# Reordering the filler work of VectorE and ScalarE in the triangular inversion of a gated delta rule, and starting GpSimd's multiply earlier

### What does this kernel compute?

```python
def gated_delta_rule(q, k, v, g, beta):
    ...
    g = jnp.cumsum(to_chunks(g), axis=-1)
    decay = jnp.exp(jnp.where(incl, g[..., :, None] - g[..., None, :], -jnp.inf))
    kb = k * beta[..., None]
    lower = jnp.where(strict, jnp.einsum('nbhid,nbhjd->nbhij', kb, k) * decay, 0.0)
    rhs = jnp.concatenate([v * beta[..., None], kb * jnp.exp(g)[..., None]], axis=-1)
    sol = lax.linalg.triangular_solve(eye + lower, rhs, left_side=True, lower=True)
    u, w = sol[..., :DV], sol[..., DV:]
    attn = jnp.einsum('nbhid,nbhjd->nbhij', q, k) * decay
    q_dec = q * jnp.exp(g)[..., None]
    ...
    _, o = lax.scan(step, S0, (u, w, attn, q_dec, k_dec, g_last))
```

### Which lines change?

In the inversion, VectorE's filler work of the point "lower" moves from ahead of the inversion to behind the subtraction `rr` (semaphore `r1`). In each step y, VectorE's filler work of "u_sb" and "ug" moves from ahead of the decay products to behind `at`. ScalarE's exponential for `qd` moves ahead of its filler work of "u_sb" and "ug". GpSimd's multiply into `qd` no longer waits for `x8_sb`. TensorE's program is the same.

```diff
@@ VectorE, invert
                     dve.wait_ge(z["r_t"], n + 1)
                     dve.tensor_tensor(to(rr), one, of((4, 5)), ALU.subtract).then_inc(z["r1"], 1)
-                    side("a_sb")
+                    side("lower", "a_sb")
                     dve.wait_ge(z["x4"], n + 1)
@@ VectorE, meta tokens
                 last.then_inc(z["lower"], 1)
-                side("ug", "lower")
+                side("ug")
                 invert(0, m4, meta_of, meta_mask("ident_half"))
@@ VectorE, step y
                     dve.tensor_tensor(dt[:], ug[:], masks("cap_incl"), ALU.min).then_inc(z["caps"], 1)
-                    if y == 0:
-                        side("u_sb")
-                    side("ug")
                     dve.wait_ge(z["exps"], y + 2)
...
                     dve.tensor_tensor(at[:], kq[:, :, 0], dt[:], ALU.mult).then_inc(z["at_made"], 1)
-                    side("lower")
+                    if y == 0:
+                        side("u_sb")
+                    side("ug")
                     invert(y + 1, quarters, of_pair, ones8())
@@ ScalarE, step y
                     act.activation(dt[:], dt[:], ACT.Exp).then_inc(z["exps_t"], 1)
+                    act.activation(qd.rearrange("p a j n -> p a (j n)"), K.ps[:, 1:3, :], ACT.Exp).then_inc(z["exps_q"], 1)
                     if y == 0:
                         side("u_sb")
                     side("ug")
-                    act.activation(qd.rearrange("p a j n -> p a (j n)"), K.ps[:, 1:3, :], ACT.Exp).then_inc(z["exps_q"], 1)
                     invert(y + 1, by_bank, pair, flat_quads)
@@ GpSimd
                     pool.wait_ge(z["exps_q"], y + 1)
-                    pool.wait_ge(z["x8_sb"], y + 2)
                     q = S.qk[:, 0:HG, a:a + 2 * P].rearrange("p (j b) n -> p b j n", b=2)
                     pool.tensor_tensor(qd[:], qd[:], q, ALU.mult).then_inc(z["q_dec"], 1)
```

### What did one profiled run look like?

The page is one execution under the profiler, slowest core; times in us unless marked ns, Lnnn a source line. Parts: engine busy times, 40 slices in busy tenths (PEclk is TensorE's granted clock), DMA queues, the critical chain, the costliest instruction groups (busy, mean ns, idle before and its releaser), DMA issues. The chain is left out here.

```text
span 2158.9 us, 32356 instructions
## 1 busy us (share of the span) xinstructions
PE 2080.6 (96%) x13720; PEld 1673.7 (78%) x13720; DVE 1082.3 (50%) x1600; ACT 816.3 (38%) x1298; POOL 65.3 (3%) x65
## 2 busy tenths in 40 slices
PE   8989899999999899899999999999999899999999
PEld 6757668888888799667789977669786678888887
DVE  4444665777743266434355645435447444444422
ACT  4323554444432275212433532217336433233211
POOL 0011330000000000000000000000001000000000
PEclk9999899999999999999999989999999999999999
DMA  4331002222222322111223211033210232222222
GB/s 173 104 111 50 1 21 88 88 98 89 97 98 97 108 89 69 50 43 58 88 88 128 79 54 60 31 108 126 89 56 1 108 125 90 97 90 98 98 92 93
DMA packets 52719, 179.85 MB, mean 83 GB/s; under 512 B 6624, under 2 KB 11104, under 8 KB 51808
## 3 DMA queue, kind: packets, MB, share of 16 engines
q1 hardware_dynamic: 52576, 177.79, 24.0%
HBM read 166.17 MB, written 10.55 MB: 82 GB/s over the span
## 5 line engine op out<-in xcount | busy, mean ns | idle before, releaser
L280 PE MATMUL ps<-nx_hi,whi 128*128 128x512 f32 (+3 forms) x1696 | 575.1, 339 | 13.8 <-PEq L2216 7.1
L281 PE MATMUL ps<-nx_lo,whi 128*128 128x512 f32 (+3 forms) x1696 | 572.1, 337 | 0.0
L282 PE MATMUL ps<-nx_hi,wlo 128*128 128x512 f32 (+3 forms) x1696 | 571.0, 337 | 0.0
L266 ACT ACTIVATE whi<-raw 128x1024 fp32r<-128x1024 f32 x282 | 297.4, 1055 | 592.5 <-PE ps L282 537.2
L275 DVE TENSOR_TENSOR wlo<-raw,whi 128x1024 fp32r<-128x1024 f32 x282 | 344.5, 1222 | 272.9 <-ACT whi L266 272.6
L280 PEld LDWEIGHTS ps<-nx_hi,whi 128*128 128x128 f32 x1696 | 321.9, 190 | 57.8 <-issue 10.8
L281 PEld LDWEIGHTS ps<-nx_lo,whi 128*128 128x128 f32 x1696 | 321.9, 190 | 34.1
L282 PEld LDWEIGHTS ps<-nx_hi,wlo 128*128 128x128 f32 x1696 | 322.2, 190 | 33.5
L280 PE MATMUL ps<-mixer_out,whi 128*128 128x512 f32 x384 | 153.7, 400 | 5.8 <-PEq L2927 3.8
L282 PE MATMUL ps<-mixer_out,wlo 128*128 128x512 f32 x384 | 152.9, 398 | 0.0
L281 PE MATMUL ps<-mixer_out,whi 128*128 128x512 f32 x384 | 152.8, 398 | 0.0
(11 more groups left out here) (470 smaller groups left out, 2723.1 us busy)
## 6 DMA issues: line engine op xcount, KB each, us to landing
raw<-stream_dram SPq DMA_DIRECT2D x285, 512.0 KB, 3.4
arena<-keys_dram SPq DMA_DIRECT2D x1, 2112.0 KB, 9.0
h_sb<-x_dram SPq DMA_DIRECT2D x4, 512.0 KB, 6.9
mixer_floats<-cmp_w_k_dram SPq DMA_DIRECT2D x8, 256.0 KB, 4.0
mixer_floats<-cmp_w_v_dram SPq DMA_DIRECT2D x8, 256.0 KB, 4.3
h_dram<-h_sb SPq DMA_DIRECT2D x1, 2048.0 KB, 8.2
gate_dram<-arena SPq DMA_DIRECT2D x1, 2048.0 KB, 7.2
keys_dram<-h_sb SPq DMA_DIRECT2D x1, 2048.0 KB, 9.2
```

The source lines that it names most:

```text
L266: act.activation(K.whi[:, n % HL], K.raw[:, n % RAW], ACT.Copy).then_inc(K.s_hi, 1)
L280: pe.matmul(out, whi, xhi, start=start, stop=False, skip_group_check=skip)
L281: pe.matmul(out, whi, xlo, start=False, stop=False, skip_group_check=skip)
L282: return pe.matmul(out, wlo, xhi, start=False, stop=stop, skip_group_check=skip)
```

### How fast was the old version?

| what | value |
|---|---|
| time, median of three runs | 2160.14 us (2158.34 to 2161.01) |
| time of the profiled execution | 2161.01 us |
| its span | 2158.9 us |
| TensorE busy | 2080.6 us, 96% of the span |
| VectorE busy | 1082.3 us, 50% |
| ScalarE busy | 816.3 us, 38% |
| GpSimd busy | 65.3 us, 3% |
| filler matmuls L2147, all 720 | 298.2 us busy (three groups of 240) |
| TensorE waiting at L2303, the inversion's first transpose | 2.0 us in two waits |

### What did the forecast say?

TensorE was taken to bound both delta rule stages. The sum 2 x (1.75 + 0.55 + 2.36) = 9.3 us slower gave 2169.4 us; predicted was 2169.2, range 2163.8 to 2171.6, slower 0.83.

### Did it help?

Run time went up by 0.58%.

The changed kernel takes 2172.0 us (median of six runs, 2170.1 to 2174.9) against 2159.9 us for the kernel before (median of six, 2158.1 to 2162.6): 1.0058 times as long, 95% interval 1.0047 to 1.0070, so 12.2 us slower by the medians. The profiled execution of the changed kernel was the longest of them all: 2178.3 us, with a span of 2176.2 us.

A forecast was written before the change was run, and what follows sets the result against it.

The forecast's parts named there:

- The held product: GpSimd's 2.40 us multiply beside VectorE's mask product: L2482 held until GpSimd ends, near 905.15.
- The chain from it to TensorE: In y = 0 chunk 1's eviction ends near 907.6, transpose 1.75 us later; in y = 1 transpose 0.55 us late.
- The moved eviction: In y = 1 chunk 10 needs chunk 8's eviction, moved behind rr: TensorE stalls 2.36 us a group, 4.7 in all.
- The rival: TensorE's later waits, 0.47 us at chunk 12, swallow part of the stall; with GpSimd harmless, 2162.5 us; no own chance given.
- The gain: In y = 0, with chunk 1's filler moved away, the transpose comes 0.4 us earlier: 0.8 us won in two groups.

### Why was the prediction right on the two waits and too small in its sum?

In short: the changed kernel was forecast at 9.3 us slower (2169.4 us, settled at 2169.2, with a range of 2163.8 to 2171.6) and was 12.2 us slower, 2172.0 us. "Filler" is here the work on another projection that all engines do in the gaps of the inversion; TensorE does it in 15 chunks of 24 matmuls, and VectorE evicts each chunk from its PSUM bank. The mask product is VectorE's 128x512 product with a constant mask in front of the inversion, from which TensorE's first transpose of the inversion starts. Each of the two groups of heads has two steps, y = 0 and y = 1.

**What cost the time.** The main cause is that GpSimd's multiply now starts beside VectorE's mask product and holds it (2.85 us instead of 0.69 us). The second is that VectorE evicts chunk 8 later, which stops TensorE for 2.37 us in each group. With that multiply early and chunk 8's eviction left where it was, the kernel took 1.0045 times as long as before (about 9.7 us more); with the multiply late and the eviction moved, 1.0021 times (about 4.5 us); with neither, 1.0008 (0.9992 to 1.0025), no difference that the times can show. All together it was 1.0058, or 12.2 us, and 1.0071, or 15.2 us, when the changed kernel was measured again. In waits alone the two causes are about equal (4.4 us more for the first, 4.7 us for the second, in both groups). What sets the first ahead is the slow clock that followed every one of its 2.7 us waits, and only some of the others.

**The held product: right.** It was forecast that VectorE's mask product would be held until GpSimd's 2.4 us multiply ends, because a tiny product with two SBUF inputs elsewhere in the kernel took 0.45 us instead of 0.16 us and ended with a GpSimd operation. The mask product took 2.85 us in all four steps instead of 0.69, and 0.69 again in the run where GpSimd waited. It ended 0.54 us behind the multiply. The Trainium skill, "SBUF — State Buffer", section "SBUF: two separate sides", states this as a lock held for a whole instruction; the run with the multiply in two instructions agrees, as VectorE and GpSimd took turns there.

**The chain from it to TensorE: right.** The product delays chunk 1's eviction, and TensorE's last matmul ahead of the transpose needs that bank. Forecast were the end of that eviction near 907.6 us and a transpose 1.75 us late; seen were an end at 907.70, a wait of 2.71 us and a transpose 1.89 us late (908.25 instead of 906.27, less 0.09 us that was there ahead of the step). In step y = 1 the transpose was to come 0.55 us late; it came 0.53 us late, after a wait of 0.47 us.

**The moved eviction: right.** TensorE has two banks for the filler, chunk 10 needs the one of chunk 8, and VectorE now evicts chunk 8 only behind the subtraction `rr` of the inversion. Forecast: a 2.36 us wait in each group; seen: 2.37 us. With VectorE's filler of the point "lower" back in its old place this wait was gone. The rival, that a later wait of 0.47 us at chunk 12 swallows part of it, did not come true: that wait was there as before.

**The gain: smaller than forecast, and too small to matter.** The kernel before waited only 2.0 us for the mask product in the whole run. Undoing both costly parts left a wait of 0.56 us at chunk 3 in place of 1.00 us at the transpose, and the transpose came 0.27 us earlier where 0.4 us was forecast for each group.

**The step that failed: the sum left out what a standstill does to TensorE's clock.** The sum of 9.3 us counted the waits alone, and in that it was right: the waits grew by about 9 us. But it took the work behind a wait to go on as fast as before. Behind each of the four long waits of the profiled run the granted clock fell to the lower level (0.54 to 0.66 over 4 to 6 us), and the filler started every 0.43 us instead of every 0.23 us. That turned 1.98 us at the transpose of y = 0 into 3.47 us five microseconds later. The Trainium skill, "TensorE: Matmul & The Clock Gate", section "Wait — 56ns, not 53.3ns?", gives 426.7 ns from start to start at 512 columns on the slow clock and 215.7 ns on the fast one; the trace agrees on the first and shows 0.23 us for the second.

The missing 2.9 us (12.2 less 9.3) is of that kind. With TensorE kept at work through the y = 0 waits, by matmuls whose products are thrown away, the kernel took 2166.5 us instead of 2172.3, though chunk 1 was evicted no earlier. The size is less certain than the cause. In the second trace of the changed kernel the four slow stretches cost about 6 us, some 1.5 us each, which with the waits makes the 15.2 us measured on that chip. The first measurement, 12.2 us with an interval of about 10 to 15 us, shows less. The executions of one kernel also differ by several microseconds among themselves (those of the kernel before lay between 2151.3 and 2163.8 us on one chip).

**The range failed for the same reason.** It ended at 2171.6 us, hardly above the sum, since everything doubtful in the sum was on its cheap side: whether GpSimd holds the product at all. No term could come out dearer. A low clock behind the new waits was such a term, and the trace of the kernel before shows it behind a wait of the same length. Far from the inversion TensorE waits 2.67 us for VectorE, and the clock behind it is at the lower level:

```profile
1611.86 2.36 PE L2815 MATMUL ps<-const_sb,mixer_floats 128*128 128x128 f32 x10 [2.67 <-DVE arena L1744]
```

```profile
1606.00:1610.00 4.00, 3.19 (x26) 2.57 (x24) 1.48 (x2) 1.06 (x1) 0.00 (x0) 1.00 0.00 0
1612.00:1615.00 3.00, 3.00 (x15) 3.00 (x16) 0.69 (x1) 0.92 (x2) 0.00 (x0) 0.50 0.00 0
```

**What stays open.** Whether a wait of this length lowers the clock is not the same each time. The 2.7 us waits were followed by a low clock in all six cases. Those of 2.37 us were followed by one in both groups and both traces of the changed kernel and in both groups of the run with the multiply in two instructions, but in one group of two with GpSimd's multiply late, and in neither behind y = 0 waits that TensorE had worked through: seven of ten. With the multiply in two instructions, the y = 0 waits of 2.55 us were followed by one in one group of two. What decides it was not tried.

### What carries over to other kernels?

Before an operation is moved to run earlier on GpSimd, look at which VectorE operations then run beside it. One with two SBUF inputs was held here until the GpSimd instruction had ended, 2.85 us instead of 0.69. Before eviction work is moved out of the way of a chain, count the banks and find the matmul that needs the one evicted. Where TensorE is busy without a break, price a new wait of 2.4 to 2.7 us at its own length, and let the range reach up by about 1.5 us more for the slow stretch that followed 13 of the 16 such waits in the traces here.

### What did the runs show of the hardware that was not expected?

- After 13 of 16 standstills of TensorE of 2.4 to 2.7 us its clock fell to 1.2 GHz for some 3 to 6 us, and the cost comes after the wait, in stretches that show as 100% busy.
- 22 useless matmuls made the changed kernel 5.8 us faster, more than the 3 us that the slow stretches directly behind the filled waits had cost; the low clock behind the untouched 2.37 us waits was gone too.
- VectorE and GpSimd hold each other up in both directions: with the multiply in two halves, the second half took 1.74 us against 1.29 us for the first.
